# SwiGLU decoder block on eight cores: order of two products per unit, first-tile preparation, and places of loads, stores and squares

**Profiler page.** The page is one execution under the profiler, slowest core; times in us unless marked ns, Lnnn a source line. Parts: engine busy times, 40 slices in busy tenths (PEclk is TensorE's granted clock), DMA queues, the critical chain, the costliest instruction groups (busy, mean ns, idle before and its releaser), DMA issues.

```text
span 2207.7 us, 36729 instructions; the slowest of 8 cores (2188.5 to 2207.7 us)
## 1 busy us (share of the span) xinstructions
PE 2115.3 (96%) x9990; PEld 968.9 (44%) x10192; DVE 1319.8 (60%) x1866; ACT 941.1 (43%) x1845; POOL 1030.5 (47%) x974
## 2 busy tenths in 40 slices
PE   5999989999999999999999999999999999999998
PEld 2444444444444444444444444444444444444443
DVE  6626476368572667637666357754766844864545
ACT  4405446146250546505525145632634622626243
POOL 4626366074372618418246344724705705727260
PEclk9999999999999999999999999999999999999999
DMA  8989775663689888534467577744255254342324
GB/s 186 180 187 179 165 168 123 169 151 112 155 160 117 154 211 246 158 115 106 139 150 145 134 188 195 223 137 131 84 160 143 87 161 121 96 118 95 117 82 157
DMA packets 253251, 325.80 MB, mean 148 GB/s; under 512 B 150016, under 2 KB 182912, under 8 KB 253056
## 3 DMA queue, kind: packets, MB, share of 16 engines
q1 hardware_dynamic: 230160, 269.39, 43.3%
q0 software_dynamic: 22752, 53.52, 16.5%
q10 hardware_dynamic: 144, 0.52, 0.1%
HBM read 284.60 MB, written 58.72 MB: 156 GB/s over the span
## 4 chain that ended last, share of the span: by engine, by line
PE 81%; issue 5%; DMA 4%; DVE 3%; ACT 3%; POOL 2%; SPq 1%; DVEq 0%; ACTq 0%; POOLq 0%
PE ps L383 41%; PE ps L491 27%; PE ps L508 8%; DMA ring<-wf 3%; PE ps L657 3%; PE ps L517 2%; DMA ring<-scr 1%; DVE xnb L1059 1%; DMA h<-x 1%; ACT xnb L720 1%; POOL ring L1536 0%; DVE g L1161 0%; DVE h L1103 0%; SPq L1633 0%; PE ps L608 0%
## 5 line engine op out<-in xcount | busy, mean ns | idle before, releaser
L383 PE MATMUL ps<-xnT,ring 128*128 128x512 bf16 x4832 | 1085.2, 380 | 31.5 <-ACT ps L802 7.3
L383 PEld LDWEIGHTS ps<-xnT,ring 128*128 128x128 bf16 x4936 | 477.2, 98 | 616.8 <-issue 65.1
L491 PE MATMUL ps<-ring,actT 128*128 128x512 bf16 x2756 | 616.7, 382 | 22.3 <-DMA ring<-scr 11.8
L491 PEld LDWEIGHTS ps<-ring,actT 128*128 128x128 bf16 x2816 | 276.8, 98 | 356.2 <-issue 32.1
L1173 DVE SCALAR_TENSOR_TENSOR h<-ps,h 128x512 f32<-128x512 f32 x256 | 176.7, 691 | 323.7 <-PE ps L491 323.5
L1532 POOL TENSOR_TENSOR ring<-ring 128x512 bf16<-128x512 bf16 x176 | 216.1, 1228 | 255.7 <-DMA ring<-scr 211.4
L802 ACT ACTIVATE ps<-ps 128x512 f32<-128x512 f32 x174 | 101.2, 582 | 405.6 <-PE ps L383 404.9
L1534 POOL TENSOR_TENSOR ring<-ring 128x512 bf16<-128x512 bf16 x176 | 218.3, 1240 | 118.3 <-DMA ring<-scr 103.7
L508 PE MATMUL ps<-ring,xmT 128*128 128x512 bf16 x1002 | 226.1, 382 | 2.6 <-DMA ring<-wf 1.4
L1536 POOL TENSOR_TENSOR ring<-ring 128x512 bf16<-128x512 bf16 x176 | 226.5, 1287 | 0.0
L1145 DVE TENSOR_TENSOR actT<-g,ps 128x512 bf16<-128x512 f32 x176 | 120.3, 683 | 150.2 <-ACT g L795 112.6
(11 more groups left out here) (87 smaller groups left out, 1821.8 us busy)
## 6 DMA issues: line engine op xcount, KB each, us to landing
ring<-scr SPq DMA_DIRECT2D x153, 512.0 KB, 4.7
ring<-scr SPq DMA_DIRECT2D x121, 384.0 KB, 3.3
ring<-wf POOLq DMA_DIRECT2D x47, 512.0 KB, 9.5
ring<-wg POOLq DMA_DIRECT2D x55, 384.0 KB, 6.9
scr<-ring SPq DMA_DIRECT2D x36, 512.0 KB, 8.5
scr<-ring SPq DMA_DIRECT2D x44, 384.0 KB, 5.9
h<-x SPq DMA_DIRECT2D x32, 512.0 KB, 6.1
y<-h SPq DMA_DIRECT2D x32, 512.0 KB, 7.1
```

The costliest lines, as they stand in the source:

```text
L383: r = e.matmul(out=bank[:], lhsT=w[:, k * 128:(k + 1) * 128], rhs=xnT[:, quarter, k, :], start=(first and k == 0), stop=(k == 3), skip_gro ...
L491: r = e.matmul(out=down_bank(row)[:], lhsT=actT[:, f, row * 128:(row + 1) * 128], rhs=w[:, m % 4, :], start=(f == 0), stop=(f == nf - 1))
```

**Starting point.**

| what | value |
|---|---|
| time, median of 3 | 2205.01 us (fastest 2204.49) |
| the profiled execution | time 2209.06 us, span of its slowest core 2207.7 us |
| PE busy | 2115.3 us, 96% of the span |
| gate products, L383 | 4832 matmuls on record, busy 1085.2 us |
| PE busy from 0 to 50 us | 25.23 us |
| DVE, ACT, POOL busy | 60%, 43%, 47% |
| granted TensorE clock of the core | 0.993 of full speed |
| DMA share from 50 to 200 us | 0.91 |

**Task.**

```python
def swiglu(x, w1, w3, w2):
    return (jax.nn.silu(x @ w1) * (x @ w3)) @ w2

# x: (8, 4096, 1024) float32, D_FF = 2816, one layer
h = x
h = h + 0.5 * swiglu(rmsnorm(h, ffn1_norm), ffn1_w1, ffn1_w3, ffn1_w2)
u = rmsnorm(h, mix_norm)
u_pool, q, k, v, g = split(u @ w_in)         # 512 columns each
a = pool_mixer(u_pool, pool_w, pool_scale)   # trailing means of 2, 4, 8, 16 tokens
b = retention(q, k, v, g, ret_norm)          # 4 heads of 128, chunks of 128 tokens
h = h + concatenate([a, b]) @ w_out
h = h + 0.5 * swiglu(rmsnorm(h, ffn2_norm), ffn2_w1, ffn2_w3, ffn2_w2)
return rmsnorm(h, final_norm)
```

**Patch.**

- In every unit's second part the order of two products is exchanged: after the product into bank 7 (`s_P4`) comes the last product into `A` (`s_P5`, with its wait for ScalarE's copy, `s_c2`), and then the one into `B` (`s_P2`). Before, `s_P2` stood between.
- The token differences of the first FFN are made for 128 tokens at a time, four times (`first_token_sums`, semaphore `s_F`), and the evictions of the transposed second tile move between the norms of its rows. The first two casts wait for row 1 of the first pair, where they waited for row 3.
- A store to scratch is issued five stream places behind its block (`LAG`), where it was three.
- The gate blocks of units 9 to 11 of the first FFN are stored at their second use, not at the first.
- The first group of transposes for the second FFN stands two stream places later, behind two more loads.
- In the first projections ScalarE does all four norms after two `take_q`, where it did one after each.
- Squares and scalings of tiles ahead stand one to a unit, where they stood two to a unit, and start at other units.

```diff
-LAG = 3
+LAG = 5
+        def t_count(p, ff):
+            return 4 * ffn_no(p, ff) - 2
+        stored_at.update({2 * f + h: 1 for f in range(9, FH[0]) for h in range(2)})
 # TensorE, gate_block_a
                 if first:
-                    e.wait_ge(s_T, ffn_no(p, ff) * 4 + 1)
+                    if ffn_no(p, ff):
+                        e.wait_ge(s_T, t_count(p, ff) + 1)
+                    elif u == 0:
+                        e.wait_ge(s_F, 7)
 # TensorE, gate_block_b
                 product(psC, a[:, 2, :], 6, False).then_inc(s_P4, 1)
+                e.wait_ge(s_c2, u + 1)
+                product(A, b[:, 1, :], 2, False).then_inc(s_P5, 1)
                 if u >= 2:
                     product(B, b[:, 0, :], 1, False).then_inc(s_P2, 1)
-                e.wait_ge(s_c2, u + 1)
-                product(A, b[:, 1, :], 2, False).then_inc(s_P5, 1)
 # ScalarE, projections
                 for c in range(NTT):
+                    if ti == 0 and c == 2:
+                        for tt in range(NTT):
+                            norm1(3, tt)
                     take_q(ti, c)
-                    if ti == 0:
-                        norm1(3, c)
 # ScalarE, start and first FFN
             for tt in range(NTT):
                 norm1(1, tt)
-            evict_T(1, 0)
+                if tt == 2:
+                    evict_T(1, 0)
...
-                if 5 <= b < 9:
-                    square1(2, b - 5)
-                if b == 8:
+                if 3 <= b < 7:
+                    square1(2, b - 3)
+                if b == 7:
                     root(norm_no["n1", 2], 0, NTT)
 # ScalarE, second FFN
-                        for r in (2 * b, 2 * b + 1):
-                            if 4 <= r < 8:
-                                square1(2 * p + 4, r - 4)
-                            if r == 7:
-                                root(norm_no["n1", 2 * p + 4], 0, NTT)
+                        if 1 <= b < 5:
+                            square1(2 * p + 4, b - 1)
+                        if b == 5:
+                            root(norm_no["n1", 2 * p + 4], 0, NTT)
 # VectorE
+            def first_token_sums(tt):
+                X11, X21, X12, X22, T3, T2, T4 = (xnT[:, q, :, tt * 128:(tt + 1) * 128] for q in range(7))
+                e.wait_ge(s_xTd if tt % 2 else s_xTa, 3 + tt // 2)
+                e.tensor_tensor(out=T3, in0=X22, in1=X12, op=ALU.subtract).then_inc(s_F, 1)
+                e.wait_ge(s_F, 2 * tt + 1)
+                e.tensor_tensor(out=X12, in0=X12, in1=X11, op=ALU.subtract).then_inc(s_F, 1)
 # VectorE, start
             for tt in range(NTT):
                 norm1(1, tt)
-            evict_T(1, 1)
+                if tt == 2:
+                    evict_T(1, 1)
+                if tt == 3:
+                    first_token_sums(0)
+            first_token_sums(1)
             evict_T(1, 3)
-            for step in range(4):
+            first_token_sums(2)
+            first_token_sums(3)
+            e.wait_ge(s_F, 8)
+            for step in range(2, 4):
                 token_form(0, 0, step)
...
 # GpSimd
-            e.wait_ge(x_sem[0][3], 16)
+            e.wait_ge(x_sem[0][1], 16)
             cast_upto(2)
 # SyncE
-                if n - 6 in part_end:
-                    rows_x("n2", part_end[n - 6] - 1)
+                if n - 8 in part_end:
+                    rows_x("n2", part_end[n - 8] - 1)
```

More of the change, by code:

```diff
@@ L135, in build_nc @@
         s_T = sem("s_T")
+        s_F = sem("s_F")
         s_sumg = sem("s_sumg")
@@ L431, in gate_block_a @@
                 if first:
-                    e.wait_ge(s_T, ffn_no(p, ff) * 4 + 3)
+                    e.wait_ge(s_T, t_count(p, ff) + 3)
                 if u >= 2:
@@ L443, in gate_block_b @@
                 if f in F0:
-                    e.wait_ge(s_T, ffn_no(p, ff) * 4 + 4)
+                    e.wait_ge(s_T, t_count(p, ff) + 4)
                 product(psC, a[:, 2, :], 6, False).then_inc(s_P4, 1)
+                e.wait_ge(s_c2, u + 1)
+                product(A, b[:, 1, :], 2, False).then_inc(s_P5, 1)
                 if u >= 2:
                     product(B, b[:, 0, :], 1, False).then_inc(s_P2, 1)
-                e.wait_ge(s_c2, u + 1)
-                product(A, b[:, 1, :], 2, False).then_inc(s_P5, 1)
             def bank_7_free(p, ff, f):
@@ L937, in retention_piece @@
                     scale_ret(0, 0)
+                    scale_ret(0, 1)
                 if ti == 0 and r == 22:
                     take_fold(0, 3, psum[4])
-                    scale_ret(0, 1)
+                    scale_ret(0, 2)
                 if ti == 0 and r == 23:
-                    scale_ret(0, 2)
                     scale_ret(0, 3)
@@ L1123, in token_form @@
                     e.tensor_tensor(out=T3, in0=X22, in1=X12, op=ALU.subtract).then_inc(s_T, 1)
-                else:
-                    e.wait_ge(s_T, 4 * ffn_no(p, ff) + step)
+                elif ffn_no(p, ff) or step == 3:
+                    e.wait_ge(s_T, t_count(p, ff) + step)
                 if step == 1:
@@ L1378, in vector_program @@
                     inverse(norm_no["n1", 2], 0, NTT)
-                    scale1(2, 0)
-                    scale1(2, 1)
+                if b >= 8:
+                    scale1(2, b - 8)
             gated1(0, 0, NF - 1)
@@ L1447, in vector_program @@
                         block_b(p, 1, f)
[L1448 to L1452, removed]
+                        if b == 6:
+                            inverse(norm_no["n1", 2 * p + 4], 0, NTT)
+                        if b >= 6:
+                            scale1(2 * p + 4, b - 6)
                     gated1(p, 1, NF - 1)
```

**Predicted.** TensorE, busy 96% of the span, was taken as the bound. Gains of 19 us less 15 to 18 us of bubbles were to leave 2 to 5 us less; the stated forecast was 2201 us, between 2183 and 2219.

**Outcome.** The kernel now needs 1.1% more time.

The kernel after takes 2235.1 us (median of 10 runs; before 2210.56 us, median of 10). The ratio is 1.011, with an interval from 1.0087 to 1.0132: about 24 us slower, outside the range of 2183 to 2219 us.

A forecast was written before the change was run, and what follows sets the result against it.

The forecast's parts named there:

- the price of the exchange: Product into A, covered by only one product during ScalarE's copy: 0.1 us of bubble per unit, 15 to 18 us over 176 units.
- the row the prediction rested on: Units 0 and 1, without a product into B: weight loads idle 0.49 us, the first 0.11 us after the copy's end.
- strongest way to the other side: Bubble of 0.2 us in each unit as ScalarE's other work delays the copy: 35 us lost, 19 won, 2221 us; no separate chance.
- later stores were counted as a gain: Down products: later stores, with loads ahead of the transposes, should free SyncE for the 11.8 us scratch wait; 6 us counted.
- the start: First products waited for token differences until 38.64 us; in pieces and partly ahead, these should come 3 us sooner.
- blocks cast a second time: Six blocks fewer to store at the start should help the down products' 7.0 us wait for cast weights; 3 us counted.
- waits for weights from scratch: Down products waited 11.8 us for weights from scratch; 6 us of gain counted.
- The 4.0 us wait in the first projections: This one wait goes, but TensorE then comes earlier to casts whose time is set elsewhere; 2 us of gain counted.
- The wait for the addition: Wait of 6.6 us behind the last product into A should shrink by 5, since that product ends one product earlier.

**Why the prediction was wrong.**

**The main cause: the exchange leaves ScalarE's copy under one product, and that cover is 0.19 us too short in every plain unit.** TensorE adds the last product of a unit into a bank only after ScalarE has copied the bank's earlier sum out; the old order had two products in between, the new one has one. With the old order put back in the changed kernel the time fell from a ratio of 1.011 to 1.0005, about 23 us; with the exchange alone on the kernel before it rose to 1.0087, about 19 us. A plain unit (with no other matmuls between its products) takes 6.23 us where it took 6.04. The second cause, about 10 us, is told below. The forecast was 4 us faster, the result about 24 us slower.

**The step that failed in the price of the exchange: one small bubble for all units alike.** The prediction saw the mechanism and gave it 0.1 us in each of 176 units, 15 to 18 us. The traces of the changed kernel with the new and with the old order, compared unit by unit in medians of the cores, show three kinds. In 88 units the bubble is 0.19 us, 16.8 us in all. In 13 units it is 0.67 to 0.86 us, 10.3 us in all, where the prediction's sum had 0.1 us each like everywhere. In the 42 units with other matmuls between the two parts, of the retention above all, there is none (6.71 us with twelve of them, in both orders). The rest cancels, and the sum is 25.7 us. That the plain units alone come to the 15 to 18 us is luck: twice the bubble in half the units.

The 0.19 us: the row the prediction rested on, from a unit that had the new order by nature, had 0.49 us of idle weight loads in front of the product. Ordinarily a weight load of 98 ns comes every 0.22 us, so the idle time between two is 0.12 us, and 0.37 us of the 0.49 were excess; every plain unit after the change shows the same 0.49 us, and the unit grows by 0.19. The prediction put the copy (0.60 us) and its signal (0.11 us) against a product of 0.9 us; a unit of seven products takes 6.04 us, so one takes 0.86 us. By these figures 0.15 us would have been to spare, so something more than copy and signal stands in the turn. The Trainium skill, TensorE: Matmul & The Clock Gate, section "Step-by-step: what each phase is for", says that TensorE pulls weight loads ahead of matmuls in flight. The trace agrees as far as it goes: in front of this product the loads stand still until 0.11 us behind the copy, so its first load is not done ahead. How the 0.19 us divide between that load and the matmul's own latency was not measured.

The 13 units: in each of them ScalarE loads its activation table again (1.28 us) ahead of this copy, behind the square root of a norm. ScalarE, and the weight loads of TensorE behind it, in the kernel after and then at the same place before:

```profile
637.13 1.28 ACT L803 ACT_TABLE_LOAD   x1
...
638.96 0.58 ACT L820 ACTIVATE g<-ps 128x512 f32<-128x512 f32 x1
...
639.65 3.37 PEld L388 LDWEIGHTS ps<-xnT,ring 128*128 128x128 bf16 x17 [1.52 <-issue]
```

```profile
628.75 1.28 ACT L795 ACT_TABLE_LOAD   x1
...
631.27 2.72 PEld L383 LDWEIGHTS ps<-xnT,ring 128*128 128x128 bf16 x14 [0.66 <-issue]
```

The wait of TensorE's matmul there is 1.05 us after and 0.19 us before: the second product had covered nearly all of it. Fourteen of the 17 listed waits for the copy (12.2 us) stand 2.55 us behind the start of such a table load. The prediction's "strongest way to the other side", 0.2 us per unit because ScalarE's other work delays the copy, had the right bubble for plain units but not its reason (ScalarE was idle for 0.61 us in front of those copies), and with 35 us for all units alike it was too high.

**The other step that failed: later stores were counted as a gain.** The prediction had them free loads from scratch. With stores at three places again the changed kernel was 0.45%, about 10 us, faster; with the later stores alone the kernel before waited 6.2 to 16.2 us near 680 us on all eight cores, where two had waited 8 to 10 us. What the traces show in its place: the store's wait had also kept four transposes behind the casts of the down weights in SyncE's program. Without it they go out first. In the changed kernel the six casts of down weights took 16.9 to 26.4 us to land (the median of each core) where they took 8.5 to 19.8 before, and TensorE stood 5 to 15 us for one cast, on all cores. That it is the transposes that slow the casts is argued from this order; no run moved them alone. On the slowest core the 14.6 us of idling ended at 695.27 us, and TensorE began again at a lower clock: between 690 and 700 us the granted clock was 0.54 of full speed, close to the lower level of 1.2 GHz; between 700 and 710 us it was 1.00.

```profile
690.00:700.00 10.00, 4.73 (x14) 1.85 (x15) 1.05 (x2) 0.00 (x0) 0.53 (x1) 0.54 0.69 195
```

The columns are the stretch, its length, the busy time of PE, PEld, DVE, ACT and POOL, then the clock, the DMA share and GB/s.

**A step with the wrong sign: the start.** The prediction had the first token differences 3 us sooner; the first product that needs them starts 3 to 4 us later. The change puts an eviction in front of the last row's norm on ScalarE and VectorE, and that eviction waits for transposes which stand behind TensorE's first products. The timeline of the start after:

```profile
28.67 1.05 ACT L728 ACTIVATE xnb<-h 128x1024 bf16<-128x1024 f32 x1
...
30.64 5.08 DVE L1068 SCALAR_TENSOR_TENSOR xnb<-h,rstd,gain 128x1024 bf16<-128x1024 f32 x1
...
35.86 1.01 PE L382 MATMUL ps<-ident,xnb 128*128 128x128 bf16 x8 [7.31 <-DVE xnb L1068]
```

Before, the square of this row began at 24.25 us, its scaling at 26.64 us, and its transposes at 31.36 us. So the last row comes 4.5 us later, and the quicker sums in pieces win only part of it back: with the old order of the products the first half of the gates was 2.5 us shorter against a start 4.1 us longer.

**Also missed: blocks cast a second time.** The change saves the store of six gate blocks at the start; the prediction counted a gain. Their second cast falls beside the first retention. With these blocks stored at their first use again, two units there went from 8.7 and 10.7 us to 6.2 and 7.9 us. In these two units the kernel after waited 2.3 and 2.8 us for VectorE's addition, 5.1 of the 6.1 us of that wait. And the squares of later tiles, one to a unit in place of two, had no term at all: with the old order of the products put back two halves of gates with such squares were 6.5 us shorter than before, a gain that no run isolates.

**What was right.** The waits for weights from scratch went, and for more than counted: four down stages are 15.7 us shorter where 6 were counted. The later stores did not do it, as alone they left 10.9 us of the waits, and with the exchange and the later stores both taken back, or with the six blocks stored at their first use, the 15.7 us stayed. Of what is left the place of the transposes is the likely cause, which no run moved alone. SyncE's timeline has them ahead of the loads of down weights before, where TensorE then waited 2.7 us for scratch at 560 us, and behind three of the loads after:

```profile
547.87 6.61 SPq L1612 DMA_TRANSPOSE xnT<-xnb  x4
554.66 4.00 SPq L1703 DMA_DIRECT2D ring<-scr  x4
```

```profile
551.43 5.72 SPq L1725 DMA_DIRECT2D ring<-scr  x3
559.66 6.59 SPq L1634 DMA_TRANSPOSE xnT<-xnb  x4
```

The 4.0 us wait in the first projections went, and a late cast took it back (a wait of 6.8 us there), as the prediction feared. The wait for the addition fell by 4 us with the exchange alone (5 were counted). With the exchange and the later stores both taken back the rest of the change takes 2193.17 us, a ratio of 0.993 (0.9901 to 0.996): the mended waits and the spread squares, less the later start and the second casts, were worth 15 us, and two parts of the same change cost more than twice that.

**What to carry to other kernels.**

Between the end of a product and the next one into the same bank stand the copy, its signal and a weight load that can't be done ahead; count all three against the work in between. Look also at what else the copying engine has to do just ahead of the copy, such as a table load of 1.28 us: under two products it cost at most 0.2 us here, under one product 0.7 to 1.1. And look for a place in the profile that already has the new order, for its idle time is the price. Multiply a small bubble by the number of units that pay it before weighing it against a few long waits. A wait in an in-order issuing program may also be what keeps other transfers in a good order: before taking it away, ask what goes out sooner, and what that will stand in front of.

**What the runs showed of the hardware.**

- VectorE's scaling of a row with two operands in SBUF takes 1.28 us alone and took 5.08 us while GpSimd made three weight forms in a row (1.18 us each); a 16-element operation near 363 us took 3.80 us where it took 0.16 us before. The Trainium skill, SBUF — State Buffer, section "Who interferes with whom", says that such a VectorE instruction contends with a GpSimd one that reads SBUF, and that the shared ports are an exclusive lock. The exclusion agrees with the trace, but the wait does not end with one instruction: the 3.80 us end with the third of GpSimd's instructions that lie beside them.
- While the four transposes of one tile were out, the DMA share of the core stood high, and in one stretch little was moved. Kernel before, the columns as above, and the queue that SyncE's transfers take in the same stretch (packets, MB, time of the packets as a share of 16 engines):

```profile
680.00:690.00 10.00, 9.95 (x47) 4.51 (x46) 2.77 (x4) 0.00 (x0) 0.00 (x0) 1.00 1.23 42
```

```profile
q1 hardware_dynamic: 670, 0.17, 104.7%
```

A share of 1.23 at 42 GB/s, against 0.70 at 138 GB/s some 40 us earlier: 670 packets of this queue, of some 250 bytes each, filled the engines' time. What a transpose weighs on other transfers is better read from its time than from its bytes.
